# Attention placed between the convolution's products, modulation moved to the merging stage, and a re-staged prefix

### What is the reference?

```python
def layer(x, c, S0, conv_prev, p):
    mod = (c @ w_mod + b_mod)[:, None, :]
    sh1, sc1, g1, sh2, sc2, g2 = jnp.split(mod, N_MOD, axis=-1)
    h = rmsnorm(x, norm1_g) * (1 + sc1) + sh1
    m, S_new, buf = token_mixer(h, S0, conv_prev, ...)
    x = x + g1 * m
    h = rmsnorm(x, norm2_g) * (1 + sc2) + sh2
    gt, upv = jnp.split(h @ w_ffn_in, 2, axis=-1)
    return x + g2 * ((jax.nn.silu(gt) * upv) @ w_ffn_out), S_new, buf

def token_mixer(h, S0, conv_prev, ...):
    q, k, v, g, a, cb, cc, ch, ga, gb = jnp.split(h @ w_in, ...)
    la = jax.nn.log_sigmoid(a @ w_alpha + b_alpha) / GLA_TAU
    S_new, o = gla_recurrence(q, k, v, la, S0)     # S_t = diag(a_t) S_{t-1} + k_t^T v_t, o_t = q_t S_t
    o = o * lax.rsqrt(jnp.mean(o * o, -1, keepdims=True) + EPS) * gla_norm_g
    y_a = (o * jax.nn.silu(g)) @ w_gla_out
    conv, new_buf = causal_conv(cc * ch, conv_prev, conv_w, conv_b)   # 3 taps along the frames
    y_b = (cb * conv) @ w_conv_out
    return (jax.nn.sigmoid(ga) * y_a + jax.nn.sigmoid(gb) * y_b) @ w_o, S_new, new_buf
```

### Which lines change?

The prefix is cut into `norm_t`, `pre_gate`, `pre_keys` and `pre_state`, and `spread` lists steps of different blocks in turn; the normalised rows get 20 buffers in place of 12, the transposed blocks three in place of two, and rows are loaded one block further ahead. Attention is split into smaller steps (`gla_A`, `gla_V`, `gla_S`, `gla_O`, `gla_U`, `gla_N`, `gla_F`, `gla_C`), and `spread` lists them among the convolution's. The attention state is kept without its last decay, which the next tile's update applies. In the merged stage the products of both rotate over four PSUM banks; attention's own use the other four. The modulation's late parts move to the merging stage, and the row-form ones are computed for three sequences and then spread over the partitions by a product with `sel`. The diff, cut to its core:

```diff
-        xnP, r_xnP = ring("xnP", B0, 2048, 8, "pre")
-        xnP2, r_xnP2 = ring("xnQ", D0 + 24576, 2048, 4, "pre")
-        xnP, r_xnP = xnP + xnP2, r_xnP + r_xnP2
+        xnP, r_xnP = ring("xnP", B0, 2048, 16, "pre")
+        for o_, n_ in ((C0, 3), (C0 + 30720, 1)):
+            xa, xb = ring("xnQ%d" % o_, o_, 2048, n_, "pre")
+            xnP, r_xnP = xnP + xa, r_xnP + xb
+        NXN = 20
         hTp, r_hTp = [], []
-        for i in range(2):
-            hTp.append(view(B0 + 16384 + i * 8192, 8192).rearrange("p (k t) -> p k t", k=KT))
-            r_hTp.append([mreg("hTp%d_%d" % (i, k), [(B0 + 16384 + i * 8192 + k * 1024, B0 + 16384 + i * 8192 + (k + 1) * 1024)], "pre") for k in range(KT)])
...
+        def spread(gens):
+
+            todo = [[g, n, 0] for g, n in gens]
+            while todo:
+                e = min(todo, key=lambda x: (x[2] + 0.5) / x[1])
+                try:
+                    next(e[0])
+                    e[2] += 1
+                except StopIteration:
+                    todo.remove(e)
 
...
         def mod_tm_gen():
             for six, gB, r_gB, bo in ((2, gB1, r_gB1, 0), (5, gB2, r_gB2, D)):
+                dma("sp", grow[0:3, 1, :], bcp_d[0:3, bo:bo + D], [], [r_grow[1]])
+                for k in range(KT):
+                    u = wrow(w_mod[k * 128:(k + 1) * 128, six * D:(six + 1) * D])
+                    for hf in range(2):
+                        mm(psf(6 + hf)[0:3, :], cTb[:, k, :], u.row(hf * 512, 512), k == 0, k == KT - 1, [r_cTb, u.reg], [r_ps[6 + hf]])
+                    yield
+                for hf in range(2):
+                    tt(grow[0:3, 0, hf * 512:(hf + 1) * 512], psf(6 + hf)[0:3, :], grow[0:3, 1, hf * 512:(hf + 1) * 512], ALU.add, [r_ps[6 + hf], r_grow[1]], [r_grow[0]])
+                yield
                 for ty in range(2):
                     R = 128 if ty == 0 else 64
-                    dma("sp", gB[0:R, ty, :], bcp_d[0:R, bo:bo + D], [], [r_gB[ty]])
-                bs = [newpair(), newpair()]
-                for k in range(KT):
-                    u = wrow(w_mod[k * 128:(k + 1) * 128, six * D:(six + 1) * D])
-                    for ty in range(2):
-                        R = 128 if ty == 0 else 64
-                        for hf in range(2):
-                            b = bs[ty] + hf
-                            mm(psf(b)[0:R, :], cB[:, ty, k, 0:R], u.row(hf * 512, 512), k == 0, k == KT - 1, [r_cB, u.reg], [r_ps[b]])
-                for ty in range(2):
-                    R = 128 if ty == 0 else 64
-                    b = bs[ty]
-                    tt(gB[0:R, ty, :], psf2(b)[0:R, :], gB[0:R, ty, :], ALU.add, [r_ps[b], r_ps[b + 1], r_gB[ty]], [r_gB[ty]])
-                yield
-
...
-        def norm_a(tiles):
+                    for hf in range(2):
+                        b = 6 + hf
+                        mm(psf(b)[0:R, :], sel[0:3, ty, 0:R], grow[0:3, 0, hf * 512:(hf + 1) * 512], True, True, [r_sel, r_grow[0]], [r_ps[b]])
+                        act(gB[0:R, ty, hf * 512:(hf + 1) * 512], psf(b)[0:R, :], AF.Copy, [r_ps[b]], [r_gB[ty]])
+                    yield
+
+
+        def norm_a(i, after=[]):
+            tiles = blk_tiles(i)
             gi = rot("ssq", 4)
+            n = len(tiles)
+            c0, c1 = gi * 4, gi * 4 + n
             srcs = []
-            n = len(tiles)
-            if any(R < 128 for _, R in tiles):
-                pass
             for j, (src, R) in enumerate(tiles):
                 xi = rot("xin", 4)
-                xo = rot("xnP", 12)
-                dma("sp", xin[xi][0:R, :], src, [], [r_xin[xi]])
+                xo = rot("xnP", NXN)
+                dma("sp", xin[xi][0:R, :], src, after, [r_xin[xi]])
+                srcs.append((xi, xo, R))
+            xts[i] = [(xo, R) for (_, xo, R) in srcs]
+            yield
+            for j, (xi, xo, R) in enumerate(srcs):
                 act(xnP[xo][0:R, :], xin[xi][0:R, :], AF.Square, [r_xin[xi]], [r_xnP[xo], r_ssq[gi]], accum_out=ssq[0:R, gi * 4 + j:gi * 4 + j + 1])
-                srcs.append((xi, xo, R))
-            c0, c1 = gi * 4, gi * 4 + n
+                yield
             act(rstd[:, c0:c1], ssq[:, c0:c1], AF.Ln, [r_ssq[gi], r_consts], [r_rstd[gi]], scale=1.0 / D, bias=consts[:, 0:1])
             act(rstd[:, c0:c1], rstd[:, c0:c1], AF.Exp, [r_rstd[gi]], [r_rstd[gi]], scale=-0.5)
+            yield
             for j, (xi, xo, R) in enumerate(srcs):
                 ts(xnP[xo][0:R, :], xin[xi][0:R, :], rstd[0:R, c0 + j:c0 + j + 1], None, ALU.mult, None, [r_xin[xi], r_rstd[gi]], [r_xnP[xo]])
-            return [(xo, R) for (_, xo, R) in srcs]
-
-        def norm_b(xts, dst, dregs, col0, gi_, si_, src, rsrc):
-            np_ = sum(R for _, R in xts if R == 128)
-            ns = sum(R for _, R in xts if R < 128)
+                if j % 2 == 1:
+                    yield
...
-        def pre_front(pb, wk):
+        def pre_gate(pb):
+
             st = pb % 2
-            yield from norm_b(xts[pb], hTp[st], r_hTp[st], 0, 1, 0, xnP, r_xnP)
             b = newbank()
             for k in range(KT):
...
+        def pre_keys(pb, wk):
+
+            st = pb % 2
             for h in range(NH):
                 b = newbank()
                 for k in range(KT):
-                    mm(psf(b), wk[h].lhs(k), hTp[st][:, k, :], k == 0, k == KT - 1, [wk[h].reg, r_hTp[st][k]], [r_ps[b]])
+                    mm(psf(b), wk[h].lhs(k), hTp[pb % 3][:, k, :], k == 0, k == KT - 1, [wk[h].reg, r_hTp[pb % 3][k]], [r_ps[b]])
...
-        def pre_gla(pb):
+        def pre_state(pb):
             st = pb % 2
             kts = []
             for t in range(4):
-                ki = rot("kdtmP", 8)
+                ki = rot("kdtmP", 5)
                 kts.append(ki)
...
+        def mbank():
+            return [2, 3, 6, 7][rot("mbank", 4)]
...
+            gst[t] = {"si": si}
+            bA, bB = 4, 5
...
+        def gla_S(t, s):
+            R = tile_cols(t)[1]
+            vi, si = gst[t]["vi"], gst[t]["si"]
+            p0, p1 = (0, R) if s is None else (32 * s, 32 * s + 32)
+            for h in range(NH):
+                mm(psf(4 + h // 2)[:, (h % 2) * 256:(h % 2 + 1) * 256], kdtm[si][p0:p1, h * 128:(h + 1) * 128], vtm[vi][p0:p1, h * 256:(h + 1) * 256], True, True,
+                   [r_kdtm[si], r_vtm[vi]], [r_ps[4 + h // 2]])
+
+        def gla_O(t):
...
+        def gla_U(t):
+
+            for h in range(NH):
+                pv = psf(4 + h // 2)[:, (h % 2) * 256:(h % 2 + 1) * 256]
+                if t == 0:
+                    tt(S32[:, h, :], S32[:, h, :], pv, ALU.add, [r_S32[h], r_ps[4 + h // 2]], [r_S32[h]])
                 else:
+                    stt(S32[:, h, :], S32[:, h, :], eb[:, h, t - 1:t], pv, ALU.mult, ALU.add, [r_S32[h], r_eb[h], r_ps[4 + h // 2]], [r_S32[h]])
+
...
+        def gla_N(t):
+
+            R = tile_cols(t)[1]
             so = rot("so", 2)
+            gst[t]["so"] = so
+            for h in range(NH):
+                if t < NPT - 1:
+                    act(Sbf[:, h, :], S32[:, h, :], AF.Copy, [r_S32[h], r_eb[h]], [r_Sbf[h]], scale=eb[:, h, t:t + 1])
+                bo = gst[t]["ob"][h // 2]
+                act(ojunk[0:R, h * 256:(h + 1) * 256], psf(bo)[0:R, (h % 2) * 256:(h % 2 + 1) * 256], AF.Square, [r_ps[bo]],
+                    [r_ojunk[h], r_ssqo[so]], accum_out=ssqo[0:R, so, h:h + 1])
+                if h == 1:
+                    yield
             act(rstdo[0:R, so, :], ssqo[0:R, so, :], AF.Ln, [r_ssqo[so], r_consts], [r_rstdo[so]], scale=1.0 / 256, bias=consts[0:R, 0:1])
             act(rstdo[0:R, so, :], rstdo[0:R, so, :], AF.Exp, [r_rstdo[so]], [r_rstdo[so]], scale=-0.5)
+            yield
+
+        def gla_F(t):
+            R = tile_cols(t)[1]
+            so, oi = gst[t]["so"], rot("og", 2)
+            gst[t]["og"] = oi
+            for h in range(NH):
+                bo = gst[t]["ob"][h // 2]
+                stt(ogb[oi][0:R, h * 256:(h + 1) * 256], psf(bo)[0:R, (h % 2) * 256:(h % 2 + 1) * 256], rstdo[0:R, so, h:h + 1],
+                    gsg[t][0:R, h * 256:(h + 1) * 256], ALU.mult, ALU.mult, [r_ps[bo], r_rstdo[so], r_gsg[t]], [r_ogb[oi]])
 
...
-            for step in range(n + 2):
-                if step < n:
-                    gla_V(order[step], wv)
-                    gla_A(order[step])
-                    yield
-                if 0 <= step - 1 < n:
-                    gla_B(order[step - 1])
-                    yield
-                if 0 <= step - 2 < n:
-                    gla_C(order[step - 2])
-
-
-        def conv_gen():
+
+            def at(i):
+                return order[i] if 0 <= i < n else None
+
+            for step in range(n + 3):
+                a, b, c, d = at(step), at(step - 1), at(step - 2), at(step - 3)
+                if a is not None:
+                    gla_A(a)
+                if c is not None:
+                    gla_F(c)
+                yield
+                if a is not None:
+                    gla_V(a, wv, 0)
```

(236 more changed lines are left out.)

111 lines of the change are left out of this document (40 added, 71 removed).

### Where does the old version spend its time?

How to read it: one execution, slowest core, us unless ns; L and a number is a source line. 1 busy time by engine, 2 the same in 40 slices (tenths; PEclk the granted TensorE clock), 3 DMA queues, 4 the chain that set the end, 5 groups by cost and what they waited for, 6 DMA issues and landing times.

```text
span 1569.4 us, 22700 instructions; the slowest of 8 cores (1561.1 to 1569.4 us)
## 1 busy us (share of the span) xinstructions
PE 1352.2 (86%) x7580; PEld 713.7 (45%) x7676; DVE 722.5 (46%) x1261; ACT 520.5 (33%) x1131; POOL 109.7 (7%) x208
## 2 busy tenths in 40 slices
PE   0477669996664775999999999999999999999997
PEld 0333334543341343555555555555555544555543
DVE  1456547642453464666643333397222354222387
ACT  2545557432441343232321111188111100111233
POOL 2100000001001001000000000101000001000000
PEclk9988769998776987999999999999999999999999
DMA  9931120206424204222121221363222203421122
GB/s 203 171 108 54 55 87 15 34 8 88 94 41 59 43 1 81 41 41 35 29 47 28 37 45 28 61 215 55 41 41 39 30 1 47 68 41 31 38 121 101
DMA packets 43233, 94.21 MB, mean 60 GB/s; under 512 B 5264, under 2 KB 8224, under 8 KB 43120
## 3 DMA queue, kind: packets, MB, share of 16 engines
q0 software_dynamic: 29264, 53.02, 22.3%
q1 hardware_dynamic: 13856, 39.74, 7.7%
HBM read 135.49 MB, written 10.25 MB: 93 GB/s over the span
## 4 chain that ended last, share of the span: by engine, by line
PE 72%; ACT 10%; DVE 7%; issue 6%; DMA 5%; POOL 0%; ACTq 0%; DVEq 0%; POOLq 0%; SPq 0%
PE psum L460 69%; ACT sb_arena L443 7%; DVE sb_arena L446 3%; DMA sb_wring<-wfm 3%; PE psum L463 2%; DVE sb_arena L454 2%; ACT sb_tmpB L443 1%; DMA sb_arena<-xp 1%; DMA sb_wring<-w_mod 1%; DMA sb_wring<-w_in 1%; DVE sb_arena L457 1%; ACT sb_rstd L443 1%; DVE sb_arena L450 1%; ACT sb_rstdo L443 1%; ACTq L170 0%
## 5 line engine op out<-in xcount | busy, mean ns | idle before, releaser
L460 PE MATMUL psum<-sb_arena,sb_wring 128*128 128x384 bf16 (+3 forms) x4405 | 801.9, 342 | 4.6 <-DVE sb_arena L446 2.0
L460 PEld LDWEIGHTS psum<-sb_arena,sb_wring 128*128 128x128 bf16 x4448 | 431.6, 97 | 368.1 <-issue 8.3
L460 PE MATMUL psum<-sb_wring,sb_arena 128*128 128x512 bf16 (+2 forms) x1615 | 374.8, 387 | 44.3 <-DVE sb_arena L457 16.0
L443 ACT ACTIVATE sb_tmpB<-psum 128x384 f32<-128x384 f32 (+1 forms) x264 | 140.2, 532 | 595.4 <-PE psum L460 556.5
L460 PEld LDWEIGHTS psum<-sb_wring,sb_arena 128*128 128x128 bf16 (+1 forms) x1660 | 163.0, 101 | 243.9 <-issue 73.3
L446 DVE TENSOR_TENSOR sb_arena<-psum,sb_tmpB 128x384 bf16<-128x384 f32 (+4 forms) x214 | 123.8, 586 | 282.2 <-PE psum L460 265.7
L446 DVE TENSOR_TENSOR sb_arena<-psum,sb_arena 128x512 f32<-128x512 f32 (+6 forms) x164 | 120.5, 736 | 80.2 <-PE psum L460 73.0
L433 POOL DMA_DIRECT2D sb_wring<-wfm x140 | 75.4, 541 | 799.8 <-PE psum L460 760.9
L463 PE MATMUL psum<-sb_identb,sb_arena 128*128 128x128 bf16 (+2 forms) x636 | 64.7, 256 | 68.3 <-DVE sb_arena L450 26.4
L446 DVE TENSOR_TENSOR sb_tmpB<-psum,sb_tmpB 128x384 f32<-128x384 f32 (+2 forms) x80 | 47.7, 598 | 148.4 <-PE psum L460 146.5
L460 PE MATMUL psum<-sb_arena 128*128 128x256 bf16 (+4 forms) x400 | 83.3, 361 | 24.9 <-DVE sb_arena L454 20.6
(11 more groups left out here) (88 smaller groups left out, 533.8 us busy)
## 6 DMA issues: line engine op xcount, KB each, us to landing
sb_wring<-wfm POOLq DMA_DIRECT2D x140, 256.0 KB, 4.9
sb_arena<-xm SPq DMA_DIRECT2D x32, 512.0 KB, 7.8
sb_arena<-xp SPq DMA_DIRECT2D x16, 512.0 KB, 11.1
ym<-sb_arena SPq DMA_DIRECT2D x16, 512.0 KB, 2.6
sb_wring<-w_ffn_out POOLq DMA_DIRECT2D x22, 256.0 KB, 4.4
sb_wring<-w_in POOLq DMA_DIRECT2D x16, 256.0 KB, 11.5
sb_wring<-w_mod POOLq DMA_DIRECT2D x16, 256.0 KB, 5.4
sb_wring<-w_o POOLq DMA_DIRECT2D x8, 256.0 KB, 4.6
```

The source lines that it names most:

```text
L443: return P.op("act", lambda e: e.activation(out=out, in_=in_, func=func, **kw), reads=reads, writes=writes)
L460: return P.op("pe", lambda e: e.matmul(out, lhsT=lhsT, rhs=rhs, start=start, stop=stop), reads=reads, writes=writes)
```

### How fast was the old version?

| | us |
|---|---|
| time, median of 3 runs | 1575.71 (1572.96 to 1578.52) |
| the profiled execution's own time | 1570.98 |
| its span on the slowest core | 1569.4 |
| TensorE (PE) busy | 1352.2 (86%) |
| DVE busy | 722.5 (46%) |
| ACT busy | 520.5 (33%) |

### Faster or slower?

Run time went down by 6.3%.

| | before | after |
|---|---|---|
| time, us | 1574.3 | 1475.9 (1473.83, 1475.87, 1476.27) |
| ratio, 95% interval | | 0.9371 (0.9337 to 0.9405) |
| span of the profiled execution, us | 1569.4 | 1474.7 |

What follows compares the result with a forecast made beforehand. The prediction took the order of small dependent steps, not TensorE, as the limit around the change. Its sum was 1575.7 - 106 (merged stage) + 30 (modulation) - 25 (prefix) = 1475 us, range 1425 to 1522.

Steps and rivals of the forecast that it cites:

- The merged stage: Attention and convolution: the convolution's products go into TensorE's waits in attention, 300 us in place of 406, minus 106 us.
- 275 us of products and 25 of waits: Merged stage: 171 us of convolution and 104 us of attention products, plus some 25 us from busier DVE and fewer PSUM banks.
- The modulation in the merging stage: Merging stage, without idle TensorE: the moved modulation products lengthen it, about 20 us plus 10 us of weight waits, plus 30.
- the 10 us that were added for weights: Merging stage: the modulation's weights share its ring, so 10 us of weight waits were added.
- The prefix: Prefix: ACT no longer holds behind the second block's rows and steps of different blocks overlap, minus 25 us.
- an 18.7 us piece of row transfer: Prefix: taken as ACT holding 18.7 us behind the second block's rows, a hold the change would remove.
- Slower: Merged stage: attention's chain and convolution's DVE work queue in order, taking 406 us; about 1595 us in all, chance 0.05.

### Why the time was forecast right, and its main cause was not

The forecast was 1475 us, and the kernel took 1475.9, 98.4 less than before. The main cause is that attention itself was rebuilt: from one frame tile to the next it took 9.94 us before and takes 7.31 now when it runs apart, 42 us over its 16 periods, and the forecast put this at nothing. The modulation's move gained 26 us, the overlap with the convolution 16 and the prefix 11. The forecast's three terms came out as follows.

**The merged stage: forecast minus 106 us, measured minus 112, for another reason.** Of the 106 us, 45 were the modulation leaving attention (235 to 190) and 61 the overlap: attention's old 190 us and the convolution's 171, laid into one another, were to take 300. The forecast took attention's order of steps as given and let the convolution's products fill TensorE's waits in it. That step failed. With attention and convolution one after the other, and all else as changed, the kernel took 1491.2 us: the overlap itself is worth 16 us. With attention's old order among the convolution's products, as the forecast had it, the kernel took 1531.4 us. What the forecast added up, 275 us of products and 25 of waits, came true (TensorE is busy 283.8 of 305.0 us at a clock of 0.97), but only on the rebuilt attention.

Two things shortened attention. With attention ahead of the convolution, the old order of steps put back cost 24 us; in it the final scaling of a tile stands right behind ACT's statistics of the same tile, and DVE waits 3.0 us a tile there, against 1.8 in the new order. That run also put back the old hand-out of PSUM banks; among the convolution's products, with the new banks, the old order cost 56 us. And the late decay takes the state's scalings off the loop from tile to tile: the early decay put back cost 30.5 us, of which 29.6 stand in the tile period (9.16 against 7.31 us). The overlap depends on the new order. The old order is 16 us slower among the convolution's products (1531.4) than ahead of them (1514.9): while DVE stands behind ACT it also holds the convolution's evictions, and TensorE's waits for DVE in that stage were 59.4 us against 18.4.

**The books of that stage.** Before, attention with modulation took 242.6 us; rebuilt and alone it took 145.3. ACT takes the reciprocal root of the statistics once a tile, so its starts give the tile periods before: the first row shows the first and the last, the second is the start between the eighth period and the ninth:

```profile
L443 ACT ACTIVATE sb_rstdo<-sb_ssqo,sb_consts x17: 297/297/298, 396.4 to 609.9; 128x4 f32<-128x4 f32 x16, 64x4 f32<-64x4 f32 x1
```
```profile
530.32 0.30 ACT L443 ACTIVATE sb_rstdo<-sb_ssqo,sb_consts 128x4 f32<-128x4 f32 x1
```

The last eight periods, free of modulation, took 79.6 us; the first eight, with its products between the tiles, 133.9, which is 54 more. So of the 97 us that attention lost, 42 are the shorter period and 54 left with the modulation (this from the trace; no run moves the modulation alone). The forecast counted 45 of the 54. This row of TensorE before shows one part, 16.00 us idle until DVE had ended one tile's scaling and then 7.08 us of broadcast copies of the conditioning, which the product with `sel` replaces:

```profile
490.32 3.96 PE L460 MATMUL psum<-sb_wring,sb_arena 128*128 128x512 bf16 x8 [16.00 <-DVE sb_arena L457]
```

The convolution alone took 174.2 us before and 176.0 on its four PSUM banks, and the overlap took off 16: minus 97 plus 2 minus 16 is, rounded, the minus 112.

**The modulation in the merging stage: forecast plus 30 us, measured plus 28.** The mechanism was right: it lengthens a stage without idle TensorE. Of the 10 us that were added for weights, the chain shows one wait, of 6.17 us. With the 54 us that left attention, the move gains about 26 us; the forecast had its gain in the merged stage.

**The prefix: forecast minus 25 us, measured minus 11.3.** The reading that failed: an 18.7 us piece of row transfer in the chain was taken for an engine's wait, and for the second block's rows; ACT's reads show the third's. ACT worked through most of it and stood idle for 1.68 us at its end. The change even made a wait there: the second block's statistics run after the first block's transposes, so its row buffers come free later, and ACT stood 8.95 us for the third block's rows. With these statistics run early, as before the change, the gates started 8.7 us earlier and the kernel took 1468.9 us, 7 us less; that order alone is about half of the 14 us by which the term fell short. The overlap of blocks did work: the prefix in its old order on the new buffers took 1495.3 us.

**The sum** came within 1 us partly by luck: the three terms missed by 6, 2 and 14 us, the last the other way, and between the two traces the change saves 94.7 us where the forecast had 101.

**Slower** was given as attention's chain and the convolution's DVE work holding each other up. That mechanism is real, as the 1531.4 us show; with the new order of steps TensorE's waits for DVE in that stage are down to 18.4 us.

### What carries over to other kernels?

Before counting on an overlap, look at which engine stands behind which inside one iteration: a wait of DVE for ACT in the same iteration holds all that is listed behind it, products of another stage included, and here the overlap paid only once that step was listed an iteration later and the others around it (which of these moves it takes was not run apart). Then take from the loop-carried path what can be applied later, as the decay here. Read a transfer in the chain of waits as time in flight; the engine's idle time stands in its own rows.

### What did the runs show of the hardware?

Cores that run the same instructions can have different granted clocks at the same place. With attention's old order put back ahead of the convolution, two cores of one execution from 400 to 490 us, first core 7 and then core 1:

```profile
400.00:490.00 90.00, 71.91 (x455) 40.31 (x453) 54.01 (x114) 50.81 (x172) 0.00 (x0) 0.91 0.00 1
400.00:490.00 90.00, 66.63 (x471) 37.56 (x471) 57.15 (x119) 48.94 (x165) 0.00 (x0) 1.00 0.01 1
```

TensorE's busy time is longer at the lower clock, for about as many products, so busy shares at different clocks cannot be compared. Core 1 had the full clock although its TensorE waited longer for DVE, 25.0 us in all against 16.3, the longest wait 2.0 us against 1.9. The tile period was 8.3 us on both, so TensorE's clock did not set it. What made the clocks differ is not shown. The Trainium skill, "TensorE: Matmul & The Clock Gate", in "What's actually happening", has the throttled clock as the default state, which activity releases; these two rows do not decide whether that made the difference.
